# Place of the expert held outside the slot rings: third instead of first in TensorE's order

## What was changed

The expert outside the rings is now expert 2, the third in TensorE's order. Experts 0 and 1 are the ones preloaded into the two sets of slots. The refill of expert 3 waits for the gate and up product of expert 0 (its down for the down product of expert 0), that of expert 4 for those of expert 1; from expert 5 on a refill waits as before. TensorE's work for an expert is the same, and so is what is loaded. The rest of the diff is renaming.

```diff
@@ the storage outside the rings
-        first_gate = xT[:].rearrange("p k t -> p (k t)").rearrange("p (k n) -> p k n", k=KD)
-        first_up = area(80, 96).rearrange("p (k n) -> p k n", k=KD)
-        first_down = [area(16, 24), area(96, 104)]
+        extra_gate = xT[:].rearrange("p k t -> p (k t)").rearrange("p (k n) -> p k n", k=KD)
+        extra_up = area(80, 96).rearrange("p (k n) -> p k n", k=KD)
+        extra_down = [area(16, 24), area(96, 104)]
@@ SyncE, early load of two down matrices
-                            sp.dma_start(slot3(s, 2), experts[2][:, 1 + par]).then_inc(loaded[s], 16)
+                            sp.dma_start(slot3(s, 2), experts[2][:, par]).then_inc(loaded[s], 16)
@@ SyncE, fetch
-                def fetch(e, par, first):
+                def fetch(e, par, before=None):
                     for j in range(3):
                         s = EXPERT_SLOTS[par][j]
-                        if first:
-                            if s >= MIX_SLOTS:
+                        if before is not None:
+
+                            if before:
+                                sp.wait_ge(*main[L].at(done[j], before))
+                            elif s >= MIX_SLOTS:
                                 continue
-
-                            sp.wait_ge(*release(L, tenant[L][s]))
+                            else:
+                                sp.wait_ge(*release(L, tenant[L][s]))
                             src = experts[j][:, e]
                         else:
...
-                fetch(1, 0, True)
-                fetch(2, 1, True)
+                fetch(0, 0, 0)
+                fetch(1, 1, 0)
 
                 sp.wait_ge(*residual_added.at(L, 2 * len(tiles_of(L))))
                 for f in range(2):
-                    sp.dma_start(first_down[f], experts[2][:, 0, f]).then_inc(first_down_in.sem, 16)
+                    sp.dma_start(extra_down[f], experts[2][:, 2, f]).then_inc(extra_down_in.sem, 16)
                 sp.wait_ge(*nrm[2 * L + 1].at("ready", len(tiles_of(L))))
-                sp.dma_start(first_up, experts[1][:, 0]).then_inc(first_gate_up_in.sem, 16)
+                sp.dma_start(extra_up, experts[1][:, 2]).then_inc(extra_gate_up_in.sem, 16)
                 sp.wait_ge(*logits_done.at(L, 1))
-                sp.dma_start(first_gate, experts[0][:, 0]).then_inc(first_gate_up_in.sem, 16)
-                with sp.Fori(1, PAIRS - 1) as i:
+                sp.dma_start(extra_gate, experts[0][:, 2]).then_inc(extra_gate_up_in.sem, 16)
+                fetch(3, 0, 1)
+                fetch(4, 1, 2)
+                with sp.Fori(2, PAIRS - 1) as i:
                     for par in range(2):
-                        fetch(2 * i + 1 + par, par, False)
-                fetch(NE - 1, 0, False)
+                        fetch(2 * i + 1 + par, par)
+                fetch(NE - 1, 0)
@@ TensorE
-                expert(main[L], 0, 0, 0, True, None, ring_in, 0)
-                expert(main[L], 1, 0, 1, False, EXPERT_SLOTS[0], ring_in, 1)
-                with pe.Fori(1, PAIRS - 1) as i:
+                expert(main[L], 0, 0, 0, True, EXPERT_SLOTS[0], ring_in, 0)
+                expert(main[L], 1, 0, 1, False, EXPERT_SLOTS[1], ring_in, 1)
+                expert(main[L], 2, 0, 0, False, None, ring_in, 1)
+                expert(main[L], 3, 1, 1, False, EXPERT_SLOTS[0], ring_in, 2)
+                with pe.Fori(2, PAIRS - 1) as i:
                     expert(main[L], 2 * i, i - 1, 0, False, EXPERT_SLOTS[1], ring_in, i)
                     expert(main[L], 2 * i + 1, i, 1, False, EXPERT_SLOTS[0], ring_in, i + 1)
@@ VectorE (its "first" case, which reads the up half from PSUM bank 5, is now "extra")
-                expert(main[L], 0, 0, 0, "first")
-                expert(main[L], 1, 1, 1, True)
-                with dve.Fori(1, PAIRS - 1) as i:
+                for par in range(2):
+                    expert(main[L], par, par, par, True)
+                expert(main[L], 2, 0, 2, "extra")
+                expert(main[L], 3, 1, 2, True)
+                with dve.Fori(2, PAIRS - 1) as i:
@@ GpSimd, before the load of the second gate rows into g2b
-                pool.wait_ge(*main[L].at("down_done", 1))
+                pool.wait_ge(*main[L].at("down_done", 3))
```

More of the change, by code:

```diff
@@ L322, in program @@
             modulation_slice_done=12, mod_rows_ready=2, mod_turned=1, mod_columns_ready=1, x_modulated=KD,
-            mod_stored=64, first_gate_up_in=32, first_down_in=32, gate1_in=32, mod2_in=80, gate2_in=32, router_in=64, gain_rows_in=32, head_gain_in=16,
+            mod_stored=64, extra_gate_up_in=32, extra_down_in=32, gate1_in=32, mod2_in=80, gate2_in=32, router_in=64, gain_rows_in=32, head_gain_in=16,
             projection_done=28, projection_evacuated=28, softplus_ready=2, key_exponent_ready=2, bound_gap_ready=0,
@@ L339, in program @@
             "mod_turned", "mod_columns_ready", "x_modulated"))
-        first_gate_up_in, first_down_in = signal["first_gate_up_in"], signal["first_down_in"]
+        extra_gate_up_in, extra_down_in = signal["extra_gate_up_in"], signal["extra_down_in"]
         modulation_slice_done, head_gain_in = signal["modulation_slice_done"], signal["head_gain_in"]
@@ L929, in gate_up @@
                     if slots is None:
-                        pe.wait_ge(*first_gate_up_in.at(L, 32))
+                        pe.wait_ge(*extra_gate_up_in.at(L, 32))
                         for k in range(KD):
-                            for m, w in enumerate((first_gate, first_up)):
+                            for m, w in enumerate((extra_gate, extra_up)):
                                 for hf in range(2):
@@ L957, in down @@
                     if slots is None:
-                        pe.wait_ge(*first_down_in.at(L, 32))
-                        parts = [first_down[k // 2].rearrange("p (j n) -> p j n", j=2)[:, k % 2] for k in range(4)]
+                        pe.wait_ge(*extra_down_in.at(L, 32))
+                        parts = [extra_down[k // 2].rearrange("p (j n) -> p j n", j=2)[:, k % 2] for k in range(4)]
                     else:
@@ L1732, in expert @@
                         dve.wait_ge(*X.at("h_turned", b - 1))
-                    up_ = ps[:, 1 + par, DE // 2:DE] if another != "first" else ps[:, 5, 0:DE // 2]
+                    up_ = ps[:, 1 + par, DE // 2:DE] if another != "extra" else ps[:, 5, 0:DE // 2]
                     dve.tensor_tensor(hid[:, par, :], sg[:, par, :], up_, ALU.mult).then_inc(X.sem("h_ready"), 1)
```

## The program it belongs to

```python
def expert_block(args):
    toks, wts, e = args
    xb = x_pad[toks]
    hb = jax.nn.silu(xb @ w_gate[e]) * (xb @ w_up[e])
    return (hb @ w_down[e]) * wts[:, None].astype(xf.dtype)
```

## Baseline

| what | value |
|---|---|
| time, median of 3 runs (lowest to highest) | 2127.48 us (2125.28 to 2127.84) |
| the profiled execution: its time, and the span of its trace | 2127.51 us, 2125.4 us |
| PE busy | 1762.4 us, 83% of the span |
| TensorE clock granted, mean | 0.917 of full |
| chain of waits that ended last | PE 57%, DMA 29%, DVE 7%, ACT 3% |
| of it, waits for a transfer of in_w_up into the ring | 27% |
| read from and written to HBM | 546.68 MB, 21.04 MB |

### One profiled run, no edit

How to read it: one execution, slowest core, us unless ns; L and a number is a source line. 1 busy time by engine, 2 the same in 40 slices (tenths; PEclk the granted TensorE clock), 3 DMA queues, 4 the chain that set the end, 5 groups by cost and what they waited for, 6 DMA issues and landing times.

```text
span 2125.4 us, 22501 instructions
## 1 busy us (share of the span) xinstructions
PE 1762.4 (83%) x8863; PEld 871.0 (41%) x8863; DVE 508.8 (24%) x973; ACT 381.2 (18%) x622; POOL 118.6 (6%) x199
## 2 busy tenths in 40 slices
PE   5998897999985977878888399979967888888884
PEld 3445666544444332323333145658833322222221
DVE  2223755201234100001000323862141000000002
ACT  3321336300010000000000235362010000000001
POOL 0000000000001000000000100000001000000000
PEclk8999998999985998999999799999978998999897
DMA  9756573312332899999999721324473999999993
GB/s 354 221 198 222 179 255 105 119 60 72 119 155 91 333 409 407 411 414 411 412 415 417 275 62 60 119 60 159 142 296 147 417 420 418 416 416 418 414 419 147
DMA packets 115199, 562.36 MB, mean 265 GB/s; under 512 B 14201, under 2 KB 16425, under 8 KB 82369
## 3 DMA queue, kind: packets, MB, share of 16 engines
q1 hardware_dynamic: 93120, 516.86, 61.3%
q0 software_dynamic: 11424, 30.96, 4.8%
q10 hardware_dynamic: 10592, 13.65, 1.8%
HBM read 546.68 MB, written 21.04 MB: 267 GB/s over the span
## 4 chain that ended last, share of the span: by engine, by line
PE 57%; DMA 29%; DVE 7%; ACT 3%; issue 2%; SPq 1%; DVEq 0%; POOLq 0%; ACTq 0%; POOL 0%
PE ps L611 54%; DMA ring<-in_w_up 27%; DMA ring<-in_w_ada 1%; PE ps L817 1%; SPq L572 1%; DMA scr<-expert_outputs,scr 0%; PE ps L923 0%; PE ps L620 0%; SPq L556 0%; DVE scr L1762 0%; DVE scr L1346 0%; DVE scr L1763 0%; DVE scr L1348 0%; PE ps L954 0%; ACT scr L1199 0%
## 5 line engine op out<-in xcount | busy, mean ns | idle before, releaser
L611 PE MATMUL ps<-ring,scr 128*32 128x512 f32 (+2 forms) x2176 | 572.5, 645 | 115.0 <-DMA ring<-in_w_up 112.4
L611 PE MATMUL ps<-scr 128*128 128x128 f32 (+8 forms) x2136 | 378.0, 461 | 97.1 <-DVE scr L1738 43.3
L611 PEld LDWEIGHTS ps<-ring,scr 128*32 128x32 f32 (+2 forms) x2176 | 184.0, 139 | 499.9 <-issue 450.4
L611 PE MATMUL ps<-xT,ring 128*128 128x512 f32 (+1 forms) x896 | 327.0, 522 | 8.0 <-ACT scr L1088 4.6
L611 PEld LDWEIGHTS ps<-scr 128*64 128x64 f32 (+3 forms) x2136 | 178.6, 153 | 240.8 <-issue 202.5
L1734 DVE TENSOR_TENSOR scr<-scr,ps 128x256 f32<-128x256 f32 x64 | 27.0, 421 | 872.0 <-ACT scr L1251 872.0
L611 PEld LDWEIGHTS ps<-xT,ring 128*128 128x128 f32 x896 | 171.7, 192 | 155.7 <-issue 142.2
L611 PE MATMUL ps<-ring,xT 128*128 128x512 f32 (+1 forms) x448 | 171.2, 538 | 7.3 <-issue 7.3
L1251 ACT ACTIVATE scr<-ps 128x256 f32<-128x256 f32 x64 | 24.5, 383 | 627.0 <-PE ps L611 627.0
L611 PEld LDWEIGHTS ps<-ring,xT 128*128 128x128 f32 x448 | 84.2, 191 | 84.8 <-issue 81.9
L1255 ACT COPY scr<-ps 128x512 f32<-128x512 f32 x64 | 37.4, 585 | 357.4 <-PE ps L611 357.4
(11 more groups left out here) (238 smaller groups left out, 1090.4 us busy)
## 6 DMA issues: line engine op xcount, KB each, us to landing
scr<-in_w_down SPq DMA_DIRECT2D x62, 2048.0 KB, 22.9
ring<-in_w_gate SPq DMA_DIRECT2D x62, 2048.0 KB, 17.6
ring<-in_w_up SPq DMA_DIRECT2D x62, 2048.0 KB, 22.7
ring<-in_w_ada SPq DMA_DIRECT2D x24, 2048.0 KB, 11.8
ring<-in_w_in SPq DMA_DIRECT2D x20, 2048.0 KB, 8.7
scr<-mod_rows POOLq DMA_DIRECT2D x16, 512.0 KB, 5.6
ring<-in_w_out SPq DMA_DIRECT2D x4, 2048.0 KB, 10.6
expert_outputs<-scr ACTq DMA_DIRECT2D x64, 128.0 KB, 8.0
```

Of the source, the lines that this page charges most:

```text
L611: return pe.matmul(o, a, b, start=first, stop=last)
```

## On the chip

Run time went down by 0.55%.

The changed kernel takes 2115.56 us (median of 4 runs, 2113.67 to 2117.43) beside 2127.66 us before (4 runs, 2125.28 to 2128.50): ratio 0.9945, 95% interval 0.9928 to 0.9962. A second measurement of the same kernel, beside 18 runs of before, gave 2115.01 us and a ratio of 0.9934 (0.9920 to 0.9947). So it is faster, by 12 to 14 us, inside the predicted range; the forecast had been 17.5 us.

The account below looks back on a forecast made before the run. The prediction took TensorE to bound each layer's first experts and the weight stream the rest; stream shifts of 9.0 us in layer 0 and 8 to 9.2 in layer 1 sum to 17 to 18 us off, 2110.0 us, range 2104.0 to 2117.0.

Parts of the forecast that it names:

- What bounds the stage: Expert stage of each layer: TensorE bounds the first experts, the weight stream from about expert 5, some 22 us every second expert.
- The head start: First refill of each layer, released by expert 0's products alone: 12.8 us earlier in layer 0, 12.7 us in layer 1.
- The gap: Before expert 5's refill, which waits for expert 3's gate and up: the queue idles some 4 us.
- What is left of the head start: Stream from expert 5 to the layer's end: 9.0 us earlier in layer 0, 9.2 or maybe 8 us in layer 1.
- The working behind the 9.0 us: Layer 0, expert 5's stream: old start 734.7 us (700.3 us, 34.4 us for six transfers) less new start 725.7 us.
- The strongest way to slower: First experts: earlier refills collide with row gathers and stores, gap before expert 5 exceeds the head start; 2133 us, slower 0.02.

## Review

### Why the prediction held, and where its sum was too large

The main cause of the outcome is that the stream of expert weights starts one expert earlier in each layer, and keeps about half of that head start. With the release of the first refill alone put back to its old place the kernel took 2128.55 us, ratio 1.0001 to before; with it early, 2115.0 us, beside 2128.0 us before. With it early in layer 0 alone the kernel was faster by 0.31%, or 6.6 us, and with it early in both by 0.66%, or 14.0 us.

- **What bounds the stage** was taken to be TensorE for the first experts of a layer and the weight stream from then on. Right. In the chain of waits the first transfer of an up matrix now begins at 750.6 us instead of 726.2 us, and transfers of the same kind, 22 to 24 us every second expert, run to the end of layer 0. Layer 0's shift, 6.5 us at expert 9, is 6.3 us at expert 30.
- **The head start** was forecast as 12.8 and 12.7 us. Right: from the start of expert 0's products to the issue of the first refill it was 21.9 us before and is 9.3 us in layer 0, 12.6 us less. In layer 1, from two traces of each kernel, it is 11.9 to 13.5 us less.
- **The gap** before expert 5's refill was forecast, because that refill waits for expert 3, which TensorE reaches no sooner. Right: the memory queues, which ran at 410 GB/s beside it, fell to 114 GB/s in layer 0 and to 1 GB/s in layer 1. With the gap of layer 0 removed, by putting the outside expert fourth so that this refill is issued at 712 instead of 724.6 us, the kernel took 2108.2 us; with a longer gap, by putting it second, 2121.4 us. The order of the three, and layer 0's shifts of 3.2, 6.3 and 10.2 us beside gaps of 7.1, 3.0 and 0 us, show that a gap costs about what it lasts. The forecast took 3.8 us off layer 0's head start for it (12.8 - 9.0); the kernel without it had 3.9 us more.
- **What is left of the head start** was forecast as 9.0 and 8 to 9.2 us, 17 to 18 in sum. This is the step that was sized wrongly. Measured are 6.2 to 6.4 us in layer 0 and, from two traces of each kernel, 6.4 to 7.6 us in layer 1: 13 to 14 in sum. The gap was the only loss that the sum had; behind it the shift was to reach the end of the layer whole. But without any gap, with the outside expert fourth, layer 0 keeps 10.2 of its 12.6 us. These 2.4 us the sum put at nothing. The length of the stream says the same: from the first issue to the landing of the last down matrix (issued at 1157.11, 1149.76 and 1146.18 us, and 22.6, 22.8 and 22.7 us to its landing) it is 479.4 us before, 485.8 us after and 481.9 us with the outside expert fourth. Of the 6.5 us that it grew by, the gap is 3.9 and the rest, 2.5 us, is there without it.
- **The working behind the 9.0 us** has two omissions that cancel, so that the gap came out at the right size is in part luck. The sum had the old stream turn to expert 5 at 734.7 us, which is the first issue plus 34.4 us for six matrices and leaves out the 2 us of start that had just been set aside; in the trace expert 4's down matrix landed at 737.0 us (issued at 718.70 us, 18.3 us to its landing). And it took the issue of the new refill, 725.7 us, for the start of its data. Issue is not data: in layer 0 that refill is issued at 724.6 us, and the stretch from 724 to 728 us carried 114 and then 254 GB/s before the rate was back at 414, which is 2.2 us of stream short of 410 GB/s. The Trainium skill, "DMA: Bandwidth & Descriptors", section "Latency and other measured facts", puts the fixed cost of a transfer at about 2 us, most of it the round trip to the target memory. What is short in these rows is of that size; that it is the same cost no run shows.
- **The strongest way to slower**, row gathers and stores that collide with the earlier refills and hold TensorE up, and a gap longer than the head start, did not happen: the pieces of the first experts in the chain are 10.52 us before and after, and the gap of layer 0 cost 3.9 of 12.6 us.

Where do the 2.4 us go that are lost even without a gap? One part is that before, the queues were not quite idle in the 12.8 us that were gained. Busy times of the kernel before, layer 0 and layer 1, in those stretches:

```profile
687.50:700.30 12.80, 12.28 (x63) 4.93 (x62) 1.45 (x3) 1.17 (x3) 1.13 (x2) 1.00 0.15 36
1615.30:1628.00 12.70, 12.18 (x61) 4.22 (x62) 1.18 (x3) 1.19 (x3) 1.11 (x2) 1.00 0.07 20
```

The DMA share of 0.15 over 12.8 us is 1.9 us of queue time, token rows that are gathered and results that are stored, and 0.9 us in layer 1. Some of that traffic now shares the queues with weights. Over the length of layer 0's stream the queues of the stores (q10) and of the gathers (q0) moved this (packets, MB, share of the 16 engines), before in 700.3 to 1179.7 us, then with the outside expert fourth in 687.0 to 1168.9 us:

```profile
q10 hardware_dynamic: 4800, 7.87, 4.4%
q0 software_dynamic: 2528, 4.63, 3.0%
...
q10 hardware_dynamic: 4960, 8.13, 4.5%
q0 software_dynamic: 2608, 4.81, 3.1%
```

That is 0.44 MB more, and 36.6 instead of 35.5 us of queue time, about 1.1 us. The Trainium skill, "DMA: Bandwidth & Descriptors", section "Issuing engines are not separate DMA queues", says that transfers issued from SP, ACT and GpSimd run on the same 16 engines and interleave. The trace agrees: beside these shares the weights have 92.7% before and 92.3% with the outside expert fourth. So row traffic accounts for about half of the 2.4 us; this was worked out from the traces and not tried by a run of its own, and where the rest goes is open.

### What to carry to other kernels

In a stage bound by a weight stream, spare storage is worth the head start that it gives to the first refills, less each gap in the stream behind them, and less the other traffic that used to run on the queues while they were idle (in layer 0 here 12.6 us of head start, 3.9 for the gap, 2.4 that were lost without one, 6.3 left). Work out for every refill which product releases it, and put the buffer that nobody refills where the order leaves no refill waiting on a product that comes late: here fourth (2108.2 us) was better than third (2115.0 us), second (2121.4 us) and first (2128 us). Charge a gap from the last data to the full rate of the next data, and not to the next issue: here the queues ran dry at about 723 us, the issue came at 724.6 us and the full rate at about 728 us.

### What the runs showed of the hardware beside this

One VectorE operation in layer 1's router, which took 0.18 us in both traces of the kernel before, took 1.73 to 1.90 us in all six traces of the changed program and its variants, the same operation each time (line 1652 of the changed kernel, 1645 of the one before). Its line in the first trace of before and in that of the changed kernel, from the chain:

```profile
1582.13 0.18 DVE scr L1645
```

```profile
1577.99 1.83 DVE scr L1652
```

Its shape is the same (128x8, in both) and the edit touches neither it nor its data; what differs is the program around it. The stretch between the two layers' experts was 418.1 and 420.5 us in the traces of before and 421.9 to 424.5 us in the six others, so about 1.6 us of each comes from this operation; some more is chance of the size of 2 us. Layer 0's experts began 0.7 to 2.8 us earlier in the six traces than in the two, and the kernel with the late refill was not slower than before in its time. What causes either is open.
